# Mixture of experts in a hybrid decoder layer: block outputs added to the tokens on chip by one-hot matmuls, and half of the blocks with 64 slots

### What is the reference?

```python
logits = (xt @ router_w + router_b)
top_vals, top_idx = lax.top_k(logits, 4)
gates = jax.nn.softmax(top_vals, axis=-1)
# per expert e, for the tokens that chose it:
gu  = xb @ w_gate_up[e] + b_gate_up[e]            # 1024 -> 2048
glu = jnp.minimum(gu[:, :1024], 7.0)
lin = jnp.clip(gu[:, 1024:], -7.0, 7.0)
act = glu * jax.nn.sigmoid(1.702 * glu) * (lin + 1.0)
y   = (act @ w_down[e] + b_down[e]) * g[:, None]  # 1024 -> 1024, added to the token's row
# then a last RMSNorm
```

### What does the change do?

- Slots: the table's second word is now the gate (a float) and not the row of `expert_rows`. `expert_rows`, its zeros, the scatters and the read-back are gone.
- Order: VectorE ranks experts 2 to 31 by their counts (three operations on 30 x 30 values and two reductions). The list then alternates an expert of the larger fifteen, as a block of three groups of 32 slots (`WIDE`), with one of the smaller fifteen, as a block of two (`NARROW`, 64 slots). Blocks 0 and 1 stay experts 0 and 1, wide. If an expert overflows its block, a further pair of blocks is run.
- Each block's result is laid out by slot with 32x256 copies on ScalarE (`evict`: 12 wide, 8 narrow), multiplied with its gates and split into an F32R high part (`high`, ScalarE) and low part (`split_rows`, VectorE). TensorE multiplies both with a one-hot matrix of slot and token (`spread_unit`: 8 units of two 512-column matmuls; block 0 has three per unit, which bring in the bias for all blocks). VectorE adds each unit to `h2` (`add_rows`). The units of block j-2 are woven into block j in four groups of two.
- At the end, TensorE runs the units of block 30, then down of block 31, then the units of block 31, each of the first and last after ScalarE and VectorE have made their rows.
- `gated(3)` moves ahead of `scaled(3)`; the third block's slots, its weights and its gather wait for the new order (`order_ready`).

```diff
-TURNS = "GGGGDDGGDDGGDDDD"
+TURNS = "GGGGDDAAGAAGDDAAGAAGDDDD"
+UNITS = 2 * TT
...
-            for n in range(KC):
-                pool.wait_ge(xbc_ready, n + 2)
-                pool.dma_start(zero_parts[n], reg_k[:, :]).then_inc(table_filled, 16)
...
-            def evict(j):
+            def evict(j, n):
                 act.wait_ge(dn_used, j * DN + 3 * DN)
-                act.wait_ge(y_room, j + 1)
-                y = bank[:, 3:5, :].rearrange("p a b -> p (a b)")
-                a.copy(y_sb.rearrange("p g x -> p (g x)"), y[:, 0:GRANULES * QUARTER]).then_inc(y_ready, 1)
+                if j is not FIRST:
+                    act.wait_ge(y_lo_tok, j)
+                for l in range(LANES):
+                    for q in range(n):
+                        ins = a.copy(y_tok[q * LANE:(q + 1) * LANE, l * QUARTER:(l + 1) * QUARTER], y_of(l, q))
+                ins.then_inc(y_ready, 1)
+            def high(j):
+                act.wait_ge(y_ready, j + 2)
+                if j is not FIRST:
+                    act.wait_ge(acc_done, j * UNITS)
+                a.activation(y_high_tok[0:BLOCK, :], y_tok[0:BLOCK, :], ACT.Copy, scale=cols[0:BLOCK, ds(j + LIST, 1)]
+                             ).then_inc(y_hi_tok, 1)
...
+            def add_rows(j):
+                for u in range(UNITS):
+                    c = slice(u % 2 * 512, (u % 2 + 1) * 512)
+                    dve.wait_ge(acc_done, j * UNITS + (u + 1))
+                    v.tensor_tensor(h2[:, u // 2, c], h2[:, u // 2, c], bank[:, 5 + u % 3, :], ALU.add).then_inc(added, 1)
...
+            with dve.Fori(0, n_pairs - 1) as p:
+                activations(2 * p + 3, expert_of(2 * p + 3), NARROW, (p * (16 * (WIDE + NARROW)) + 16 * (2 * WIDE + NARROW), WIDE))
+                split_rows(2 * p + 2, 0, p * (IDX_W + IDX_N) + 3 * IDX_W)
+                add_rows(2 * p + 2)
+                activations(2 * p + 4, expert_of(2 * p + 4), WIDE, (p * (16 * (WIDE + NARROW)) + 32 * (WIDE + NARROW), NARROW))
+                split_rows(2 * p + 3, 1, p * (IDX_W + IDX_N) + (3 * IDX_W + IDX_N))
+                add_rows(2 * p + 3)
...
+            def spread_unit(j, u, s, out, last=False):
+                if u == 0:
+                    pe.wait_ge(spread_ready, j + 1)
+                    pe.wait_ge(y_hi_tok, j + 1)
+                    pe.wait_ge(y_lo_tok, j + 1)
...
+                if u >= 3 and not last:
+                    pe.wait_ge(added, j * UNITS + (u - 2))
+                rows = slice(0, P) if j is FIRST else slice(0, BLOCK)
+                to, c = slice(u // 2 * P, (u // 2 + 1) * P), slice(u % 2 * 512, (u % 2 + 1) * 512)
+                mm(out, spread[s][rows, to], y_high_tok[rows, c], start=True, stop=False)
+                if j is FIRST:
+                    mm(out, spread[1][rows, to], y_high_tok[rows, c], start=False, stop=False)
+                return mm(out, spread[s][rows, to], y_low_tok[rows, c], start=False, stop=True)
...
+            with pe.Fori(0, n_pairs - 1) as p:
+                woven(2 * p + 3, NARROW, WIDE, 1)
+                woven(2 * p + 4, WIDE, NARROW, 0)
+            woven(n_blocks - 1, NARROW, WIDE, 1)
+            for u in range(UNITS):
+                spread_unit(n_blocks - 2, u, 0, bank[:, 5 + u % 3, :]).then_inc(acc_done, 1)
+            for b in range(FF_BLOCKS):
+                down_block(n_blocks - 1, b, NARROW, act_last, GU)
+            for u in range(UNITS):
+                ins = spread_unit(n_blocks - 1, u, 1, bank[:, PART_BANKS[u // 2][u % 2], :], True)
```

More of the change, by code:

```diff
@@ L544, in _ @@
[L544 to L551, removed]
             for m in range(TT - 1):
                 sp.wait_ge(o_ready, m + 1)
-                sp.dma_start(out_d[m * P:(m + 1) * P, :], o_sb[m]).then_inc(out_out, 16)
+                sp.dma_start(out_d[m * P:(m + 1) * P, :], h2[:, m, :]).then_inc(out_out, 16)
@@ new lines, in gather, with base_of @@
+            def gather(n):
+                for q in range(n):
+                    g.indirect_dma_start(out=x_rows(n)[:, q, :], out_offset=None, in_=n2_parts,
+                                         in_offset=bass.IndirectOffsetOnAxis(
+                                             ap=idx_next[:, 2 * q:2 * q + 1].bitcast(U32), axis=0),
+                                         bounds_check=SEQ * LANES - 1, oob_is_err=False).then_inc(x_in, 16)
+            def base_of(j):
+                return pool.value_load(blocks[0:1, ds(2 * j, 1)], min_val=0, max_val=EXPERTS * CAPACITY)
@@ L1363, in _ @@
             place(3)
+            gated(3)
             scaled(3)
@@ L1496, in rows @@
-            def rows(m):
-                acc = h2[:, m, :]
-                for k in range(TOPK):
-                    if k % 2 == 0:
-                        dve.wait_ge(yk_in[k // 2][m], 16)
-                    steps.done(v.scalar_tensor_tensor(o_sb[m], yk(m, k // 2)[:, k % 2, :], gates[:, m * TOPK + k:m * TOPK + k + 1], acc,
-                                                      ALU.mult, ALU.add))
-                    steps.settled()
-                    acc = o_sb[m]
+            activations(FIRST, 0, WIDE)
@@ L1857, in _, with lanes @@
             turn_picked(1)
-            def lanes(first_bank, width, x, at, w, first, last):
-                out = bank[:, first_bank:first_bank - (-GRANULES * width // 512), :].rearrange("p a b -> p (a b)")
-                for g in range(GRANULES):
+            def lanes(first_bank, width, x, at, w, first, last, n=WIDE):
+                out = bank[:, first_bank:first_bank - (-n * width // 512), :].rearrange("p a b -> p (a b)")
+                for g in range(n):
                     opens = first and g * width % 512 == 0
@@ L1948, in _ @@
             pe.wait_ge(gmT_ready, 1)
[L1949 removed]
+            down(FIRST, act_rows(WIDE))
+            woven(THIRD, WIDE, WIDE, 0)
             pe.wait_ge(list_in, 16)
[L1951 to L1958 removed]
@@ L1959, in _ @@
-            ahead = pe.value_load(blocks[0:1, 2 * LIST + 5:2 * LIST + 6], min_val=EXPERTS - 1, max_val=LIST - 2)
-            with pe.Fori(2, ahead) as j:
-                woven(j)
-            gate_up(ahead)
-            down(ahead - 1)
-            pe.wait_ge(act_ready, n_blocks + 1)
-            pe.wait_ge(gu_free, n_blocks + 1)
-            for q in range(DN):
-                if q % 2 == 0:
-                    pair_here(n_blocks, q // 2)
-                for u in range(2):
-                    ins = lanes(0, QUARTER, act_last, 2 * q + u, slot(q)[:, u * D:(u + 1) * D], q + u == 0, 2 * q + u == FF_BLOCKS - 1)
-                ins.then_inc(dn_used, 1)
```

515 lines of the change are left out of this document (272 added, 243 removed).

### What did one profiled run look like?

One profiled execution on the slowest core, in us unless ns is written; L12 is line 12 of the kernel. 1 busy time (PEld: TensorE's weight loads), 2 busy tenths in 40 slices (PEclk: granted clock), 3 DMA queues, 4 the chain that ended last, 5 costly groups with the idle time before them and its releaser, 6 DMA issues.

```text
span 1487.8 us, 37236 instructions
## 1 busy us (share of the span) xinstructions
PE 1467.0 (99%) x15427; PEld 798.9 (54%) x15427; DVE 627.8 (42%) x1265; ACT 261.2 (18%) x365; POOL 336.8 (23%) x510
## 2 busy tenths in 40 slices
PE   9999999999999999999999999999999999999997
PEld 6998999977874343443434444344443444434443
DVE  6767998977546422222322223222232222322238
ACT  3544423346241000000000000000000000000004
POOL 1000000000022333222332223322233222332220
PEclk9999999999999999999999999999999999999999
DMA  3642333241429999999999999999999999999995
GB/s 135 248 152 106 114 114 113 98 156 57 162 80 340 361 421 421 422 422 424 424 421 423 424 424 421 421 420 425 424 423 420 421 423 425 424 421 423 424 411 226
DMA packets 53578, 484.11 MB, mean 325 GB/s; under 512 B 12514, under 2 KB 13082, under 8 KB 21154
## 3 DMA queue, kind: packets, MB, share of 16 engines
q1 hardware_dynamic: 38690, 459.13, 74.8%
q0 software_dynamic: 14848, 24.43, 4.4%
HBM read 467.14 MB, written 24.61 MB: 331 GB/s over the span
## 4 chain that ended last, share of the span: by engine, by line
PE 87%; DMA 6%; DVE 5%; issue 1%; ACT 1%; POOL 0%; SPq 0%; DVEq 0%; POOLq 0%; ACTq 0%
PE bank L1865 61%; PE bank L1546 15%; PE bank L1737 6%; DMA n_scratch<-reg_b 1%; DMA ring<-in_moe 1%; DMA ring<-expert_rows 1%; DMA expert_rows<-moe_f,idx_now 1%; DVE reg_x L1501 1%; DMA ring<-in_w_in 1%; DVE w_lo L1004 1%; PE bank L1674 1%; PE bank L1677 1%; PE bank L1689 0%; PE bank L1675 0%; PE bank L1704 0%
## 5 line engine op out<-in xcount | busy, mean ns | idle before, releaser
L1865 PE MATMUL bank<-ring,moe_f 128*32 128x512 f32 (+1 forms) x12216 | 984.2, 485 | 3.0 <-DMA ring<-in_moe 3.0
L1865 PEld LDWEIGHTS bank<-ring,moe_f 128*32 128x32 f32 x12216 | 396.5, 110 | 589.6 <-issue 453.1
L1447 DVE STREAM_TRANSPOSE moe_f<-bank 128x768 f32<-128x768 f32 x32 | 31.5, 983 | 715.7 <-PE bank L1865 708.7
L1546 PE MATMUL bank<-n_hi,w_hi 128*128 128x258 f32 (+2 forms) x608 | 190.6, 313 | 3.1 <-DVE w_lo L1004 3.1
L1546 PE MATMUL bank<-n_lo,w_hi 128*128 128x258 f32 (+2 forms) x608 | 186.3, 306 | 0.0
L1546 PE MATMUL bank<-n_hi,w_lo 128*128 128x258 f32 (+2 forms) x608 | 186.2, 306 | 0.0
L940 ACT ACTIVATE moe_f<-moe_f 128x768 f32<-128x768 f32 x32 | 27.0, 843 | 893.3 <-DVE moe_f L1453 893.3
L651 POOL DMA_INDIRECT moe_f<-n_scratch,idx_next x93 | 102.4, 1101 | 265.8 <-DVE moe_f L1429 242.8
L1546 PEld LDWEIGHTS bank<-n_hi,w_hi 128*128 128x128 f32 x608 | 114.4, 188 | 11.1 <-issue 3.4
L1546 PEld LDWEIGHTS bank<-n_lo,w_hi 128*128 128x128 f32 x608 | 114.5, 188 | 6.9 <-issue 1.7
L1546 PEld LDWEIGHTS bank<-n_hi,w_lo 128*128 128x128 f32 x608 | 114.5, 188 | 5.5
(11 more groups left out here) (296 smaller groups left out, 1047.8 us busy)
## 6 DMA issues: line engine op xcount, KB each, us to landing
ring<-in_moe SPq DMA_DIRECT2D x184, 2048.0 KB, 12.8
ring<-in_w_in SPq DMA_DIRECT2D x24, 1024.0 KB, 6.0
ring<-in_moe SPq DMA_DIRECT2D x13, 1024.0 KB, 11.7
expert_rows<-reg_k POOLq DMA_DIRECT2D x8, 1024.0 KB, 6.5
ring<-in_w_out SPq DMA_DIRECT2D x8, 1024.0 KB, 4.9
ring<-expert_rows SPq DMA_DIRECT2D x8, 1024.0 KB, 13.5
ring<-acs_scratch SPq DMA_DIRECT2D x4, 1024.0 KB, 7.0
idx_raw<-slot_table POOLq DMA_DIRECT2D x136, 0.8 KB
```

Of the source, the lines that this page charges most:

```text
L1447: v.transpose(glu.rearrange("p b (g r) -> p g b r", g=GRANULES), gate).then_inc(gate_raw, 1)
L1546: ins = mm(out, w[:, n % 2, c * P:(c + 1) * P], x[:, c, first:first + width], start=c == 0 and m == 0, stop=c == KC - 1 and m == 2)
L1865: ins = mm(out[l * LANE:(l + 1) * LANE, g * width:(g + 1) * width], x[:, at, g * LANE:(g + 1) * LANE], w[:, l * width:(l + 1) * width], st ...
```

### How long did it take before?

| | |
|---|---|
| median of three runs | 1488.55 us |
| span of the profiled execution | 1487.8 us |
| TensorE busy | 99% of the span |
| VectorE, ScalarE, GpSimd busy | 42%, 18%, 23% |
| chain that ended last, by engine | TensorE 87%, DMA 6%, VectorE 5% |
| chain, by line | L1865 61%, L1546 15%, L1737 6% |
| DMA engines busy, 560 to 1400 us | full; 421 to 425 GB/s |

### What happened to the run time?

The edit hardly moved the run time (+0.50%).

The changed kernel takes 1495.87 us (median of four runs, 1495.30 to 1497.17) against 1488.93 us (1488.07 to 1489.32) for the kernel before: a ratio of 1.0050, 95% interval 1.0037 to 1.0063. It is slower by half a per cent, 6.9 us; 1495.7 was predicted. The profiled execution has a span of 1494.5 us (1487.8 before, so 6.7 longer).

What follows compares the result with a forecast made beforehand. TensorE was taken to bound the kernel, with DMA right behind. The terms -151.4 + 110.8 + 41.4 - 2.6 + 9.0 = +7.2 us gave a span of 1495.0 and a time of 1495.7 us, range 1470 to 1505.

Steps and rivals of the forecast that it cites:

- two large costs: In the loop over blocks: 488 added F32R matmuls, +110.8 us, and 120 round trips between 32-column groups and full array, +41.4 us.
- large gain: In the loop: 15 blocks of 64 slots drop a third of their 72 TensorE steps, -151.4 us.
- 1.92 of ones: At the beginning: matmuls of ones (line 1956) go away, -1.92 us.
- Bound: In the loop: TensorE sets the pace at 61.6 us per pair of blocks, DMA close behind at 61.
- Narrow blocks: In the loop: 15 blocks each save 24 steps of 0.43 us, 10.32 us each; -151.4 us up to down of block 30.
- Spreading matmuls: Blocks 0 to 29, inside the loop: 488 F32R matmuls of 512 columns at 0.227 us each, +110.8 us.
- Switches: In the loop: 120 round trips between 32-column groups and the full array at 0.345 us each, +41.4 us.
- The loop's new waits: In the loop: activations, additions and row splitting finish before TensorE needs them, 2.5 us to spare for activations; no cost.
- rival 2: In the loop: VectorE reaches a wide block's activations late, TensorE waits in every pair; 1518 us at 4 us late, chance 0.10.
- rival 3: In the block list: a smaller-fifteen expert with over 64 tokens adds a pair of blocks, 61.6 us; 1557 us, chance 0.03.
- The beginning: Before the loop: ones gone -1.92, `gated(3)` moved +0.5, zeros gone -1.2, ranking hidden; -2.6 us in sum.
- The end: After down of block 30: 43.3 us instead of 34.3, with TensorE idle 7 and 5 us and its clock lowered; +9.0 us.

### Why was the prediction right?

The span was to grow by 7.2 us and grew by 6.7. The two large costs and the large gain came out at their predicted sizes, and that is the mechanism. That the sum came within 0.5 us is in part luck: the beginning gave 2.2 us more than predicted, and the loop and the end took 1.5 and 0.2 more. With the beginning as predicted the change would have cost 8.9 us. The sum is a small difference of terms of up to 151 us, and slower had a chance of only 0.55. Three sections of the two traces give it by parts. The loop is taken from the last wait for block 1's weights, which stands in TensorE's timeline before as

```profile
506.87 15.72 PE L1865 MATMUL bank<-ring,moe_f 128*32 128x512 f32 x240 [1.15 <-DMA ring<-in_moe]
```

and after as

```profile
503.98 27.31 PE L1933 MATMUL bank<-ring,moe_f 128*32 128x512 f32 x360 [0.68 <-DMA ring<-in_moe]
```

to ScalarE's first copy of block 30's result (1453.50 in the earlier trace rows, 1450.96 after).

| part | predicted | measured |
|---|---|---|
| beginning, with the 1.92 of ones | -2.6 | 503.98 - 506.87 - 1.92 = -4.8 |
| loop | -151.4 + 110.8 + 41.4 = +0.8 | 946.98 - (946.63 - 1.92) = +2.3 |
| end | 43.3 - 34.3 = +9.0 | 43.54 - 34.3 = +9.2 |
| sum | +7.2 | +6.7 |

- **Bound.** TensorE's, and DMA right behind it: shown. Without the unit matmuls the pair stops at 60.65 us, 1.1 under the changed kernel's. My estimate of 61.0 was 0.35 too high. (A step of 0.43 us is one record of four gate-up matmuls side by side. The prediction also calls it two passes of 512 columns; no row shows such passes within a record, and no term rests on them.)
- **Narrow blocks.** 15 x 10.32 us: the all-wide run gives 155.9 by the medians and 154.5 by the spans, for 154.8.
- **Spreading matmuls.** 0.227 us each: the starts inside a lot are 0.23 to 0.24 apart, and the all-wide block of 36.00 us fits them, together with four trips at 0.35.
- **Switches.** 0.345 us taken; the runs give 0.34 to 0.36, and the pair after (61.72 - 51.6 - 7.26) / 8 = 0.357. At 120 trips the difference would be the 1.5 us by which the loop came out longer; but with the 32 unit matmuls of a pair at 0.23 us instead of 0.227, 0.1 us of each pair is theirs, and the runs do not part the two. The row of F32R matmuls (0.36) was the nearer one; that of the transposes (0.25) was further off. The Trainium skill (TensorE: Matmul & The Clock Gate, Step-by-step: what each phase is for, on loading the stationary operand) has TensorE pull weight loads ahead of running matmuls; here it does so inside a lot (845.69 for the matmul at 845.92) and not across a change between 32-column groups and the full array (845.59 for both). The Trainium skill's page TensorEngine Tiling (Array Packing), Key Properties, says that changing the tiling mode drains TensorE: the 0.35 us for a round trip agree with it, though the draining itself stands in no trace.
- **The loop's new waits.** None between 530 and 1445 us, as predicted; rival 2 did not occur. Nor did rival 3: the page counts 324 of ScalarE's small copies (L945), which is 17 x 12 + 15 x 8, so 32 blocks, fifteen of them narrow.
- **The beginning.** The weak term: +0.5 for `gated(3)` was right (the stretch just ahead of block 0 took 3.91 us in place of 3.39), but zeros and early loads were given -1.2, with -1.5 as the end of the range, and more came off. What sets the end of this section is a chain of transfers: the block list is sent to memory and read back, and then block 1's weights are loaded. Its pieces on the chain that ended last, after (start, us, what):

```profile
481.42 4.94 DMA block_list<-more_i
...
487.72 16.21 DMA ring<-in_moe
```

and the second of them before (the first is in the earlier trace rows):

```profile
489.25 17.57 DMA ring<-in_moe
```

The list is sent 0.6 us earlier, lands 0.9 us sooner, and the load takes 1.4 us less: 2.9 us, which stand in TensorE's timeline as block 0 starting 1.3 us earlier (465.82 before, 464.49 after) and as waits for block 1's weights of 1.4 in place of 3.0, the part that I had left out. The zeros explain 0.9 to 1.6 us of the whole. They do not explain the sooner landing of the list, which took 4.95 us with the zeros as well; its cause stays open. Nor is it the scatters: the first one of the kernel before starts at 536.82. The ranking was hidden as predicted: VectorE's list took 10.9 us instead of 4.3 and was ready at 476.1, 5 us before SyncE sent it.
- **The end.** By its own steps: layout and splitting 7.5 (7.3 predicted), units of block 30 5.9 (4.7 and half of the 2.7 for the clock), down 7.2 (7.0), layout and splitting 6.0 (5.7), first two units 2.1 (1.1 and the other half), the rest 14.75 (14.8). The clock fell where I had it fall. Stretches of the end, with the granted clock, DMA share and GB/s last:

```profile
1450.00:1460.00 10.00, 2.40 (x24) 1.48 (x13) 3.11 (x5) 7.00 (x15) 0.00 (x0) 0.79 0.00 0
1460.00:1465.00 5.00, 5.00 (x26) 3.47 (x28) 4.48 (x8) 0.00 (x0) 0.00 (x0) 0.73 0.00 0
...
1475.00:1480.00 5.00, 2.35 (x6) 1.88 (x7) 1.53 (x2) 0.96 (x1) 0.00 (x0) 0.63 0.00 0
```

In the ten microseconds between, 1465 to 1475, it was 1.00. After the idle 7.6 us the first ten unit matmuls start 0.43 us apart (the first two 0.59), at 1.2 GHz, the others mostly 0.23.

Two things went unused. The order in the loop was a free choice, and I costed the one that was written without asking what another would give: 120 switches were 41 us, and three trips a block turn the change from a loss into a small gain. And the end's 9 us had a cure in the order of two steps, worth 11.5.

### What carries over to other kernels?

Work that TensorE does in another tiling of the array should be gathered into as few lots as the PSUM banks allow: the price per round trip, 0.35 us here, is paid however short the lot is, and it ends where a lot outgrows its banks and its weight loads begin to wait for the reader. When an engine and DMA are as close as here (61.7 and 60.65 us for a pair), a cut on that engine is worth only the distance to the other's floor, and once the lead in the buffers (152 us of matmuls removed gave 26), so the floor should be measured once by leaving the work out. At the end of a kernel, where nothing covers a chain across engines, put the matmuls that are already fed between the steps of the chain.

### What was not expected of the hardware?

- A wait that hardly delays a matmul can still cost time through its weight load. In the run with two trips the bank came free some 0.05 us before the fourth unit's matmul was due, but 0.2 us after its weight load was (one matmul ahead). The matmul came 0.02 us late, the next one 0.11 us, and the held load is the only thing in the trace that tells them from the others: 5.4 us of held loads in 19 lots between 718 and 1000 us, and 0.13 us of TensorE's time in each. This is read from the trace; no run isolates it.
- Shares of the DMA engines' time that add up to 100% did not mean that the limit was reached. The changed kernel had 97.6% + 2.6% at 416 GB/s; with the unit matmuls left out it was 98.2% + 2.6% at 424 GB/s. My floor of 61.0 us per pair came from such shares and was 0.35 us too high.
- In the loop without unit matmuls, with 24 waits for weights (92 us in all, the longest 6.1), the granted clock was 0.94 in the mean and not 1.00, so part of TensorE's slack went into a lower clock.
